# Reordering the opening, the dilated attention and the closing norm of a four-layer network on one core

### What is the reference?

```
def rmsnorm(x, w=None):
    xf = x.astype(jnp.float32)
    y = xf * lax.rsqrt(jnp.mean(xf * xf, axis=-1, keepdims=True) + EPS)
...
def swiglu_2(h, w_up, w_down):
    gate, up = jnp.split(h @ w_up, 2, axis=-1)
    return (jax.nn.silu(gate) * up) @ w_down
...
DIL_PATTERNS = ((128, 1), (512, 4), (2048, 16))
def dilated_attention(q, k, v):
    outs = [dilated_branch(q, k, v, w, r) for (w, r) in DIL_PATTERNS]
    m_all = jnp.max(jnp.stack([o[1] for o in outs]), axis=0)
...
```

### Which lines change?

In the opening, VectorE makes both parts of the first weight quarter itself; the second quarter of x to be used is loaded after the second weight quarter; the first turn of x is handed on in two halves in two PSUM banks; TensorE multiplies a zeroed tile three times at three places (before the first turn, after it, and after the first weight quarter); the other turns of x are spread over the first piece, and the last quarter of x is scaled after the second piece is split. In the dilated mixer, on ScalarE the copies of turned keys and of probabilities at pieces 11 to 13 stand ahead of the weight copies; on VectorE one of each two score maskings at pieces 6 to 9, and the two at piece 11, stand ahead of the weight split; the lambda parameters are worked on at pieces 1 and 2. The parameters of a mixer are loaded after the tenth piece of the ffn before it. At the end the final gain is multiplied into x by halves, the squares and scalings go by halves, divided between ScalarE and VectorE, and there are four stores, one of them from ScalarE's queue.

```diff
@@ -315,7 +321,9 @@
                 sp.dma_start(w_raw[0][:, q * 512:(q + 1) * 512], t["weights"][0][:, q * 512:(q + 1) * 512]).then_inc(first_landed[q], 16)
-            for j in FIRST_ORDER[1:]:
+                if q == 1:
+                    load_x(FIRST_ORDER[1])
+            for j in FIRST_ORDER[2:]:
                 load_x(j)
@@ -330,10 +338,11 @@
-            for tt in range(TT):
-                sp.wait_ge(xn_ready, TT * normed0[-1] + tt + 1)
-                sp.dma_start(t["out"][tt * P:(tt + 1) * P, :], xn[:, tt, :]).then_inc(stored, 16)
-            sp.wait_ge(stored, 16 * TT)
+            for i, j in enumerate((0, 1, 3)):
+                tt, cols = j // 2, slice((j % 2) * 512, (j % 2 + 1) * 512)
+                sp.wait_ge(final_ready[j], 1)
+                sp.dma_start(t["out"][tt * P:(tt + 1) * P, cols], xn[:, tt, cols]).then_inc(stored, 16)
+            sp.wait_ge(stored, 16 * 4)
@@ -342,6 +351,7 @@
+            pool.memset(hid[:, 0, :], 0.0).then_inc(zeros_in, 1)
             pool.dma_start(gain[:, KT:], t["gains"][:, KT:]).then_inc(gain_in, 16)
@@ -428,6 +438,8 @@
                 if program[k] == "ffn":
+                    pool.wait_ge(used, first_piece[k] + 9)
                     load_params(k + 1)
@@ -445,7 +457,7 @@
                 if m == 0:
-                    for q in range(4):
+                    for q in range(1, 4):
                         part = slice(q * 512, (q + 1) * 512)
@@ -479,15 +491,22 @@
                     tt, g = j // 2, j % 2
-                    act.wait_ge(xt_done, 4 * turn + place(turn, j) + 1)
+                    opening = turn == 0 and j == 0
+                    if not opening:
+                        act.wait_ge(xt_done, 4 * turn + place(turn, j) + 1)
                     toks = slice(tt * P, (tt + 1) * P)
...
                         c = norm * KT + 4 * g + q
-                        ins = nc.scalar.activation(xt_hi[:, 4 * g + q, toks], psum3(4 + j, 4)[:, q, :], ACT.Copy,
+                        if opening and q % 2 == 0:
+                            act.wait_ge(xt_done if q else first_turned, 1)
+                        b = 2 if opening and q >= 2 else 4 + j
+                        ins = nc.scalar.activation(xt_hi[:, 4 * g + q, toks], psum3(b, 4)[:, q, :], ACT.Copy,
                                                    scale=gain[:, c:c + 1])
+                        if opening and q == 1:
+                            ins.then_inc(first_xt_hi, 1)
                     ins.then_inc(xt_hi_done, 1)
@@ -782,9 +801,6 @@
                 d4, sq = heads(B["diff"], P), B["sq"].rearrange("p (n w) -> p n w", w=P)
-                act.wait_ge(lam_sums, 1)
-                nc.scalar.activation(B["lam"][:, 2:4], B["lam"][:, 0:2], ACT.Exp).then_inc(lam_exp, 1)
                 def square_head(h):
@@ -793,7 +809,18 @@
                 for p in range(PIECES["dil_diff"]):
+                    if p == 11:
+                        turned_qk(c0 + 3, "ckt", 4, B)
+                        act.wait_ge(ot_done, o_turn0[k] + 1)
+                        pair_high(6, first_half)
+                    if p == 12:
+                        take_probs(g0 + 8)
+                    if p == 13:
+                        take_probs(g0 + 10)
                     ahead(n0 + p)
+                    if p == 2:
+                        act.wait_ge(lam_sums, 1)
+                        nc.scalar.activation(B["lam"][:, 2:4], B["lam"][:, 0:2], ACT.Exp).then_inc(lam_exp, 1)
                     for step in steps_of(p, 6, 1):
@@ -804,10 +831,6 @@
                         square_head(3)
-                    if p == 11:
-                        act.wait_ge(ot_done, o_turn0[k] + 1)
-                        pair_high(6, first_half)
-                        turned_qk(c0 + 3, "ckt", 4, B)
                     if p % 2 and p < 12:
@@ -820,12 +843,10 @@
                     if p == 12:
-                        take_probs(g0 + 8)
                         take_probs(g0 + 9)
...
                     if p == 13:
-                        take_probs(g0 + 10)
                         take_probs(g0 + 11)
@@ -860,8 +881,9 @@
                     split_hi(0, 0, True)
-                    xt_high(0, 0, FIRST_ORDER[1:])
+                    xt_high(0, 0, FIRST_ORDER[1:3])
                     split_hi(1, 1, True)
+                    xt_high(0, 0, FIRST_ORDER[3:])
                     squares(0)
@@ -881,7 +903,26 @@
                     delta_ret(k)
-            squares(norms - 1)
+            def square_half(j):
+                act.wait_ge(x_ready, 4 * (norms - 2) + j + 1)
+                nc.scalar.activation(mix[:, 4096 + j * 512:4608 + j * 512], x[:, j // 2, (j % 2) * 512:(j % 2 + 1) * 512], ACT.Square,
+                                     accum_out=hstat[:, 0, j:j + 1]).then_inc(ss_done, 1)
+            def scale_half(j):
+                tt, cols = j // 2, slice((j % 2) * 512, (j % 2 + 1) * 512)
+                act.wait_ge(final_gained, j + 1)
+                act.wait_ge(rstd_ready, TT * (norms - 1) + tt + 1)
+                nc.scalar.activation(xn[:, tt, cols], xn[:, tt, cols], ACT.Copy, scale=stat[:, 2, tt:tt + 1]).then_inc(final_ready[j], 1)
+            for j in range(4):
+                square_half(j)
+            scale_half(0)
+            scale_half(2)
+            act.wait_ge(final_ready[2], 1)
+            act.dma_start(t["out"][P:2 * P, 0:512], xn[:, 1, 0:512]).then_inc(stored, 16)
@@ -897,9 +938,9 @@
                 if isinstance(m, int) and m == 0:
-                    for q in range(4):
+                    for q in range(1, 4):
                         part = slice(q * 512, (q + 1) * 512)
-                        dve.wait_ge(hi_done if q == 3 else first_hi, 1 if q == 3 else q + 1)
+                        dve.wait_ge(hi_done if q == 3 else first_hi, 1 if q == 3 else q)
                         nc.vector.tensor_tensor(w_lo[0][:, part], w_raw[0][:, part], w_hi[0][:, part].bitcast(F32),
@@ -922,18 +963,15 @@
                 rstd = stat[:, 2, tt:tt + 1]
-                if k == norms - 1:
-                    dve.wait_ge(params_in, params_at(len(program)) + 16)
-                    nc.vector.scalar_tensor_tensor(out=xn[:, tt, :], in0=x[:, tt, :], scalar=rstd, in1=mix[:, 0:D],
-                                                   op0=ALU.mult, op1=ALU.mult).then_inc(xn_ready, 1)
-                else:
-                    nc.vector.tensor_scalar(xn[:, tt, :], x[:, tt, :], rstd, None, ALU.mult).then_inc(xn_ready, 1)
+                nc.vector.tensor_scalar(xn[:, tt, :], x[:, tt, :], rstd, None, ALU.mult).then_inc(xn_ready, 1)
...
                     tt, g = j // 2, j % 2
-                    dve.wait_ge(xt_hi_done, 4 * turn + place(turn, j) + 1)
+                    opening = turn == 0 and j == 0
+                    if not opening:
+                        dve.wait_ge(xt_hi_done, 4 * turn + place(turn, j) + 1)
                     toks = slice(tt * P, (tt + 1) * P)
@@ -941,9 +979,14 @@
                         c = norm * KT + 4 * g + q
-                        ins = nc.vector.scalar_tensor_tensor(out=xt_lo[:, 4 * g + q, toks], in0=psum3(4 + j, 4)[:, q, :],
+                        if opening and q % 2 == 0:
+                            dve.wait_ge(xt_hi_done if q else first_xt_hi, 1)
+                        ins = nc.vector.scalar_tensor_tensor(out=xt_lo[:, 4 * g + q, toks],
+                                                             in0=psum3(2 if opening and q >= 2 else 4 + j, 4)[:, q, :],
                                                              scalar=gain[:, c:c + 1], in1=xt_hi[:, 4 * g + q, toks].bitcast(F32),
                                                              op0=ALU.mult, op1=ALU.subtract)
+                        if opening and q == 1:
+                            ins.then_inc(first_xt_lo, 1)
                     ins.then_inc(xt_lo_done, 1)
@@ -1045,6 +1088,49 @@
                     norm(k + 1, 1)
+            def finish(k, o):
+                def add_half(j):
+                    half_done(o, j, first_piece[k] + PIECES[program[k]] - 1)
+                    xs = x[:, j // 2, (j % 2) * 512:(j % 2 + 1) * 512]
+                    nc.vector.scalar_tensor_tensor(out=xs, in0=bank[j][:, :], scalar=0.5, in1=xs,
+                                                   op0=ALU.mult, op1=ALU.add).then_inc(x_ready, 1)
+                def gain_half(j):
+                    tt, cols = j // 2, slice((j % 2) * 512, (j % 2 + 1) * 512)
+                    dve.wait_ge(x_ready, 4 * k + j + 1)
+                    nc.vector.tensor_tensor(xn[:, tt, cols], x[:, tt, cols], mix[:, cols], ALU.mult).then_inc(final_gained, 1)
+                def final_mean(tt):
+                    dve.wait_ge(ss_done, TT * (k + 1) + 2 * tt + 1)
+                    link(nc.vector.tensor_scalar(hstat[:, 1, tt:tt + 1], hstat[:, 0, 2 * tt:2 * tt + 1], D * EPS, None, ALU.add))
+                    dve.wait_ge(ss_done, TT * (k + 1) + 2 * tt + 2)
```

(102 more changed lines are left out.)

### What did one profiled run look like?

The page is one execution under the profiler, slowest core; times in us unless marked ns, Lnnn a source line. Parts: engine busy times, 40 slices in busy tenths (PEclk is TensorE's granted clock), DMA queues, the critical chain, the costliest instruction groups (busy, mean ns, idle before and its releaser), DMA issues.

```text
span 2068.0 us, 26897 instructions
## 1 busy us (share of the span) xinstructions
PE 2039.9 (99%) x9628; PEld 1698.5 (82%) x9628; DVE 1617.5 (78%) x2692; ACT 1004.8 (49%) x1193; POOL 74.6 (4%) x92
## 2 busy tenths in 40 slices
PE   8999999999999999999999999999999999999998
PEld 6888887888878888788888889888888888878887
DVE  6878766888788866687888888758788888677887
ACT  5445554444544465454454446345445444655443
POOL 1000100000100010000010000010001000020000
PEclk9999999999999999999999999999999999999999
DMA  7554544555655454455556544235555555434553
GB/s 295 208 198 163 185 144 158 205 194 189 236 202 193 173 185 148 156 202 197 190 201 221 184 184 163 89 116 184 202 195 191 204 201 184 163 123 157 199 193 111
DMA packets 54046, 376.62 MB, mean 182 GB/s; under 512 B 6528, under 2 KB 6672, under 8 KB 9296
## 3 DMA queue, kind: packets, MB, share of 16 engines
q1 hardware_dynamic: 51120, 364.93, 48.7%
q0 software_dynamic: 2560, 10.55, 1.7%
q10 hardware_dynamic: 288, 0.07, 0.0%
HBM read 374.47 MB, written 1.05 MB: 182 GB/s over the span
## 4 chain that ended last, share of the span: by engine, by line
PE 91%; DVE 3%; ACT 2%; issue 1%; DMA 1%; POOL 0%; DVEq 0%; ACTq 0%; POOLq 0%; SPq 0%
PE bank L1561 28%; PE bank L1563 28%; PE bank L1562 28%; PE bank L1570 1%; DMA w_raw<-weights_dram 1%; DVE w_lo L914 1%; ACT w_hi L462 1%; PE bank L1756 1%; PE bank L1974 1%; PE bank L1982 1%; PE bank L2052 0%; PE bank L2054 0%; PE bank L2053 0%; DVE mix L969 0%; PE bank L1741 0%
## 5 line engine op out<-in xcount | busy, mean ns | idle before, releaser
L914 DVE TENSOR_TENSOR w_lo<-w_raw,w_hi 128x2048 fp32r<-128x2048 f32 x344 | 787.1, 2292 | 198.3 <-ACT w_hi L462 127.1
L1561 PE MATMUL bank<-w_hi,xt_hi 128*128 128x512 f32 x1888 | 746.8, 396 | 9.3 <-DVE w_lo L903 4.2
L1563 PE MATMUL bank<-w_hi,xt_lo 128*128 128x512 f32 x1888 | 736.4, 390 | 0.0
L1562 PE MATMUL bank<-w_lo,xt_hi 128*128 128x512 f32 x1888 | 735.7, 390 | 0.0
L969 DVE STREAM_TRANSPOSE mix<-hid 32x128 f32<-32x128 f32 x1408 | 425.9, 302 | 18.3
L1561 PEld LDWEIGHTS bank<-w_hi,xt_hi 128*128 128x128 f32 x1888 | 354.9, 188 | 84.2 <-DVE xt_lo L944 5.1
L1563 PEld LDWEIGHTS bank<-w_hi,xt_lo 128*128 128x128 f32 x1888 | 354.7, 188 | 75.1
L1562 PEld LDWEIGHTS bank<-w_lo,xt_hi 128*128 128x128 f32 x1888 | 355.1, 188 | 70.9 <-issue 0.2
L462 ACT ACTIVATE w_hi<-w_raw 128x2048 fp32r<-128x2048 f32 x176 | 335.3, 1912 | 156.0 <-PE bank L1563 145.0
L529 ACT ACTIVATE w_hi<-w_raw 128x2048 fp32r<-128x2048 f32 x168 | 320.8, 1909 | 158.0 <-PE bank L1563 152.0
L1561 PE MATMUL bank<-w_hi,ht_hi 128*128 128x512 f32 x608 | 236.9, 390 | 1.2 <-issue 1.2
(11 more groups left out here) (261 smaller groups left out, 1351.1 us busy)
## 6 DMA issues: line engine op xcount, KB each, us to landing
w_raw<-weights_dram SPq DMA_DIRECT2D x345, 1024.0 KB, 4.8
mix<-a_b_gate_dram POOLq DMA_DIRECT2D x4, 1024.0 KB, 14.6
mix<-a_pool_mean_dram POOLq DMA_DIRECT2D x2, 768.0 KB, 6.0
x<-x_dram SPq DMA_DIRECT2D x4, 256.0 KB, 6.6
w_raw<-weights_dram SPq DMA_DIRECT2D x4, 256.0 KB, 6.0
out_dram<-xn SPq DMA_DIRECT2D x2, 512.0 KB, 2.6
mix<-a_pool_w_dram POOLq DMA_DIRECT2D x2, 256.0 KB, 3.6
mix<-g_ret_dram POOLq DMA_DIRECT2D x1, 512.0 KB, 6.9
```

The costliest lines, as they stand in the source:

```text
L914: nc.vector.tensor_tensor(w_lo[s][:, :], w_raw[s][:, :], w_hi[s][:, :].bitcast(F32), ALU.subtract).then_inc(lo_done, 1)
L1561: nc.tensor.matmul(out, a_hi, b_hi, start=start, stop=False)
L1562: nc.tensor.matmul(out, a_hi, b_lo, start=False, stop=False)
L1563: return nc.tensor.matmul(out, a_lo, b_hi, start=False, stop=stop)
```

### How long did it take before?

| what | value |
|---|---|
| median time of 3 runs | 2069.6 us (2069.01 to 2069.73) |
| time of the profiled execution | 2069.79 us |
| its span, first to last instruction | 2068.0 us |
| TensorE busy | 2039.9 us (99%) |
| VectorE busy | 1617.5 us (78%) |
| ScalarE busy | 1004.8 us (49%) |
| VectorE's split of one whole piece, mean | 2.29 us |
| ScalarE's copy of one whole piece, mean | 1.91 us |
| GpSimd busy | 74.6 us (4%) |
| chain that ended last, TensorE's share | 91% |
| granted TensorE clock, mean | 0.999 |

### Faster or slower?

Change in run time: -0.5%.

| | before | after |
|---|---|---|
| median | 2069.54 us (5 runs, 2068.72 to 2069.73) | 2058.8 us (5 runs, 2058.03 to 2059.6) |
| time of the profiled execution | 2069.79 us | 2059.6 us |
| its span | 2068.0 us | 2057.3 us |
| TensorE busy | 2039.9 us | 2041.2 us |

The ratio of after to before is 0.995, with a 95% interval of 0.9939 to 0.9961: the kernel became 10.7 us faster. The page of the changed kernel shows TensorE with 97% of the chain that ended last, where it had 91%.

A forecast was written before the change was run, and what follows sets the result against it. TensorE was taken to bound the kernel, busy 2039.9 of 2068.0 us, leaving about 28 us of gaps. Opening 2.0 + dilated attention 2.4 + tail 1.0 + parameters 0.3 = 5.7 us, so 2069.6 becomes 2063.9 us, range 2061.0 to 2067.2.

The forecast's parts named there:

- the sum for the mixer: Dilated attention: TensorE's waits for copies of turned keys and probabilities sum to 3.13 us; 2.4 us counted as won.
- three waits for copies on ScalarE: Dilated attention: TensorE waits 0.88 us for turned keys, 1.44 and 0.81 us for probabilities; the reorder puts those copies ahead.
- the 0.7 us held back for late weight pieces: Dilated attention: later weight pieces may take back part of the 3.13 us, so 2.4 us was counted.
- the later parameters, counted as 0.3 us: Loading of parameters: loading them later may save 0.3 us more of waits for weights.
- the opening, counted as 2.0 us: Opening: earlier first product and second piece, less some time for products with zeros, win 2.0 us.
- the forecast 7.5 us: Opening: with VectorE splitting the first quarter, the first product with weights starts near 7.5 us instead of 9.15.
- ScalarE was to reach the second piece 2 to 3 us earlier: Opening: turning the second quarter of x earlier lets ScalarE reach the second piece some 2 to 3 us earlier.
- The end, counted as 1.0 us: Tail: halves cut square (1.06 us) and scaling (1.28) to about 0.6 each; small operations and gain multiply intervene: 1.0 us.
- The strongest way to a slower kernel: Opening wins nothing, zero products cost 1.2 us, weight splits stall TensorE 4.6 us: 2071.3 us; little weight, slower 0.04.

### Why was the prediction wrong?

The forecast was faster by 5.7 us, to 2063.9 us, with a range down to 2061.0. The measured time is 2058.8 us, faster by 10.7 us: the direction was right, the size was not. By the stages of the two traces, the dilated mixer and the loading of parameters won some 7.6 us more than was counted for them; the opening and the end, counted too high by about 2.6 us, hid a part of that miss.

- **Main cause of the outcome.** The new order of ScalarE's and VectorE's work in the dilated mixer won 7.2 of the 10.7 us. With only this order put back on both engines the kernel took 2066.27 us, 7.5 us more than the changed kernel, and TensorE's six waits in that stage came back.
- **The step that failed first: which waits are in the sum for the mixer.** The forecast summed 3.13 us of three waits for copies on ScalarE and counted 2.4. The list of TensorE's waits in that stage has three more, 0.82, 0.30 and 1.64 us: behind the lambda work at the mixer's head, behind one more copy of probabilities, and behind VectorE's work on a pair of heads. The diff also changes the order there. With just the lambda work and the score maskings of pieces 6 to 9 put back, these three waits came back and the kernel took 2062.39 us, 3.6 us more. So half of the mixer's gain was never in the sum.
- **The sizes of the three that were counted.** Idle times of 0.88, 1.44 and 0.81 us cost 0.9, 1.6 and 1.0 us from start to start, 3.5 in all, since TensorE's modelled ends hide the first part of a gap (a product is shown as 0.39 us long where starts are 0.23 apart). And the 0.7 us held back for late weight pieces was not lost: the changed kernel has a single wait of 0.37 us in this stage, for an exponential of ScalarE. With ScalarE's copies alone put back the loss was 1.8 us, not 3.5; with VectorE's order at piece 11 alone put back (the weight split ahead of two score maskings) the kernel lost 3.2 us, 2.5 of them in this stage. Both orders are needed, since ScalarE's copies ahead of a weight copy delay the split, and VectorE must then have other work ahead of it.
- **Why the mechanism holds there.** ScalarE and VectorE took the work in the order in which their programs have it: a probability copy started at 1853.90, when the weight copy of 1.90 us that had begun at 1852.10 was nearly through, though TensorE had turned its input from 1851.14 on. The Trainium skill states in PSUM — Partial Sum Buffer, Engine vs sequencer instructions, that the queues of ScalarE and VectorE are strict first-in, first-out; the trace agrees, with that wait of 1.44 us for TensorE.
- **The second step that failed: the later parameters, counted as 0.3 us.** Parameters of a mixer are now loaded after the tenth piece of the ffn before it, and this was worth about 2 to 3 us. In two ffns of the kernel before parameters and weights filled the DMA engines together (share 1.00 and 1.02), ScalarE idled 2.23 and 2.60 us until a weight piece had landed, and TensorE waited 0.72 and 1.50 us. With the early loading alone put back the kernel took 2061.05 us, 2.25 us more, and the waits came back (0.89 and 0.39 us). The forecast looked at the opening, the mixer and the end, and at no other part of the ffns. The Trainium skill states in DMA: Bandwidth & Descriptors, Issuing engines are not separate DMA queues, that transfers of all issuing engines run on the same 16 DMA engines and interleave; the trace agrees, since parameters from GpSimd's queue held back weights from SyncE's.
- **The third: the opening, counted as 2.0 us.** The first product did start near the forecast 7.5 us, at 7.13. But ScalarE was to reach the second piece 2 to 3 us earlier, and it was 1.0 us (14.96 instead of 15.96): it waited 2.40 us for the second weight quarter to land and copied it at 9.07, where it copied it at 7.59 before. The 1.0 us was spent again, as the last quarter of x (1.16 us on ScalarE) now stands behind the second piece; TensorE began the third piece at 24.27 instead of 24.30. With the old opening put back the kernel took 2059.37 us, 0.6 us more, which is within the spread of the runs. In all six traces with the new opening the third piece starts 15.2 us after that copy, so the landing sets it. Why that quarter lands later is open: a quarter of x is now loaded right behind it, but a kernel with only the order of loads put back was not tried. With the products with zeros the first products came 0.23 us apart where they were 0.43 apart (that the zeros alone did this was not isolated), but TensorE waited for operands next, so this time was not won.
- **The end, counted as 1.0 us, measured 0.33.** The square and the scaling shrank by 0.43 and 0.56 us, as forecast. Against that, the gain multiply put the last add back by 0.17 us, GpSimd's power took 0.72 us where it took 0.54, and the mean in two operations, the hand-offs and the last store took the rest, 0.66 us together. This is read from the traces; a kernel with only the old end was not run.
- The strongest way to a slower kernel, late weight splits that stall TensorE, did not happen in the changed kernel; it does when VectorE's order at piece 11 alone is put back, with a wait of 2.08 us.

### What carries over to other kernels?

Before a reorder of a stage is priced, list all waits of the bounding engine in that stage and check each against the diff; here six waits were won, and the three that the forecast did not read were worth half of the gain. Price a wait from start to start of the bounding engine's instructions and not by its idle time alone. Where loads for a later stage can wait, look for idle time of the copying engine that ends with a landing: here such a landing cost TensorE time some 12 us later.

### What did the runs show of the hardware?

In the dilated mixer of the kernel before, an operation of VectorE on 128x2 values lasted 2.39 us beside a GpSimd instruction on 128x1024 values of 2.38 us that had begun 0.02 us before it, and both ended within 0.03 us of each other. In the three kernels with the old order of the score maskings on VectorE it lasted 2.38 to 2.40 us, and in five with the new one, where it comes ahead of the GpSimd instruction, 0.23 to 0.25 us. In the changed kernel four operations of VectorE that read a PSUM bank ran beside the same GpSimd instruction in 0.34 to 0.35 us each, and the next one on 128x2 values was held: it took 1.15 us, where it takes 0.16 us with GpSimd idle, and ended 0.03 us after the GpSimd instruction. The Trainium skill states in Advanced Engine Details and Errata, VectorE Performance Modes, that VectorE's second SBUF port is shared with GpSimd and that GpSimd instructions and two-port instructions of VectorE block each other; the trace agrees in that one waited as long as the other ran, and no run here shows which port an operation used. That this block alone made the wait of TensorE behind it (1.64 us, or 1.8 from start to start) was not isolated.

The second 256 KB weight quarter landed at times that differed by 1.1 us between executions of the same opening, and the whole opening shifted with it.
